# A 256-key threshold found by halving on ScalarE, modulation rows summed from 32 small units on VectorE, and single expert rows at the end

## The diff under test

- The 32 rounds are gone. VectorE turns each score into a sortable integer and splits it in a high and a low 16-bit half (7 operations of 128x1024). ScalarE halves for a threshold 16 times in the high half, VectorE joins the halves (3 operations), and ScalarE halves 16 times more. Each halving is a `Sign` over 128x1024 with a sum and two operations on 128x1, each waiting for the one before. They stand behind the copies out of the projection jobs, one or two to a job. VectorE then marks the keys over the threshold, and the first ones equal to it, in nine operations (a scan among them) spread over five levels of the first pair of the triangular inverse.
- All four modulation rows are summed by VectorE in the projections, from 32 units of 128 x 4 x 256 (512 KB), laid out by the host so that each partition reads 4 KB in one piece, in three slots that GpSimd fills by DMA; 6 units stand ahead of the first convolution and up to 5 behind each. Nothing of it is left on GpSimd or in the delta net.
- `x_own` is loaded once the selection is done, since its tile is the halvings' scratch.
- In the experts the last four slots are parts of one instead of two. The last two are gathered as u halves and then v halves. ScalarE makes the diagonals of the part before ahead of the next gelu, VectorE weighs it ahead of the last dot product. The last result is taken from PSUM half by half, the first half added and stored from GpSimd.

```diff
-        def row_weigh_dve(dve, step, n, kc):
-
-            w = weights(dve, ROWS0 + n)
-            if n == kc == 0:
+        def row_unit_dve(dve, step, u):
+
+            r, block, x = u // 8, u // 2 % 4, u % 2
+            acc = rows[:, r, block * ROW_W:(block + 1) * ROW_W]
+            if u == 0:
                 dve.wait_ge(rows_in, 16)
-            ins = dve.scalar_tensor_tensor(out=row_half(n), in0=w[:, kc, :], scalar=c_sb[:, kc:kc + 1],
-                                           in1=row_half(n), op0=ALU.mult, op1=ALU.add)
-            if kc < KC - 1:
-                step(ins)
-            else:
-                ins.then_inc(row_sum, 1)
-
-        def gate2_pool(pool, step):
-            pool.wait_ge(bg_in, 16)
-            pool.wait_ge(ada_mm, STAGES)
-            for n, src in enumerate(gate2_segs):
-                if n:
-                    pool.wait_ge(g2_sum, n)
-                if n == 1:
-
-                    pool.wait_ge(first_mm, 5)
-                    pool.memset(rows[:, 0:ROW_G2, :], 0.0).then_inc(rows_clear, 1)
-                if n == 2:
+            dve.wait_ge(unit_in[u % 3], 16 * (u // 3 + 1))
+            for i in range(KC // 2):
+                kc = KC // 2 * x + i
+                ins = dve.scalar_tensor_tensor(out=acc, in0=row_slots[u % 3][:, i, :], scalar=c_sb[:, kc:kc + 1],
+                                               in1=acc, op0=ALU.mult, op1=ALU.add)
+                if i < KC // 2 - 1:
+                    step(ins)
+                else:
+                    ins.then_inc(row_sum, 1)
+            dve.wait_ge(row_sum, u + 1)
+
+        def row_units_pool(pool):
+            for u in range(UNITS):
+                if u == UNITS // 4:
 
                     pool.wait_ge(proj_mm, KV0)
                     pool.memset(raw[:, H4:, 0:HIST], 0.0).then_inc(raw_pad, 1)
-                pool.dma_start(g2_slot, src).then_inc(g2_in, 16)
-                acc = rows[:, ROW_G2, n * G2_W:(n + 1) * G2_W]
-                pool.wait_ge(g2_in, 16 * (n + 1))
-                for kc in range(KC):
-                    step(pool.tensor_scalar(g2_slot[:, kc, :], g2_slot[:, kc, :], c_sb[:, kc:kc + 1], None, ALU.mult))
-                    ins = pool.tensor_tensor(acc, acc, g2_slot[:, kc, :], ALU.add)
-                    if kc < KC - 1:
-                        step(ins)
-                    else:
-                        ins.then_inc(g2_sum, 1)
+                if u >= 3:
+                    pool.wait_ge(row_sum, u - 2)
+                pool.dma_start(row_slots[u % 3], w_rows[u]).then_inc(unit_in[u % 3], 16)
...
-        TOPK_ROUNDS = (6, 10, 3, 3, 3, 3, 3, 1, 0, 0)
-        assert 8 * sum(TOPK_ROUNDS) == TOPK
-
-        def topk_dve(dve, step, n):
-
-            for _ in range(n):
-                step(dve.max(top8[:, :], score))
-                step(dve.match_replace(out=score, in_to_replace=top8[:, :], in_values=score, imm_value=TAKEN))
-
-        def selected_dve(dve, step):
-
-            step(dve.tensor_scalar(score, score, TAKEN / 2, MASKED, ALU.is_gt, ALU.mult))
-            dve.tensor_tensor(dm, score, distm[:, :], ALU.add).then_inc(dm_done, 1)
-
-
+        KEY_BITS = 16
+        KEY_TOP = float(2 ** KEY_BITS)
+        CUTS = 2 * KEY_BITS
+        CUTS_AFTER = {n: 1 for n in range(1, KV0)}
+        CUTS_AFTER.update({KV0 + n: 2 for n in range(16)})
+        CUTS_AFTER.update({KV0 + 6: 1, KV0 + 7: 0})
+        assert sum(CUTS_AFTER.values()) == CUTS
+        assert sum(m for n, m in CUTS_AFTER.items() if n <= KV0 + 6) == KEY_BITS
+
+        def keys_split_dve(dve, step):
+
+            bits, tmp, lo = score.bitcast(U32), key_tmp.bitcast(U32), key_lo.bitcast(U32)
+            step(dve.tensor_scalar(tmp.bitcast(I32), score.bitcast(I32), 31, None, ALU.arith_shift_right))
+            step(dve.tensor_scalar(tmp, tmp, 0x80000000, None, ALU.bitwise_or))
+            step(dve.tensor_tensor(tmp, tmp, bits, ALU.bitwise_xor))
+            step(dve.tensor_scalar(lo, tmp, 0xffff, None, ALU.bitwise_and))
+            step(dve.tensor_scalar(tmp, tmp, KEY_BITS, None, ALU.logical_shift_right))
+            step(dve.tensor_copy(key_hi, tmp))
+            dve.tensor_copy(key_lo, lo).then_inc(key_ready, 1)
+
+        def keys_join_dve(dve, step):
+
+            dve.wait_ge(cut_step, 3 * KEY_BITS)
+            dve.wait_ge(key_ready, 1)
+            step(dve.tensor_scalar(key_hi, key_hi, C_HI, KEY_TOP, ALU.subtract, ALU.mult))
+            step(dve.tensor_tensor(key_hi, key_hi, key_lo, ALU.add))
+            dve.tensor_scalar(key_hi, key_hi, -1.0, KEY_TOP, ALU.max, ALU.min).then_inc(key_ready, 1)
+
+        def cut_act(act, i):
+
+            t = C_LO if i >= KEY_BITS else C_HI
+            k = i % KEY_BITS
+            if k == 0:
+                act.wait_ge(key_ready, i // KEY_BITS + 1)
+            if i:
+                act.wait_ge(cut_step, 3 * i)
+            act.activation(key_tmp, key_hi, ACT.Sign, scale=-1.0, bias=t, accum_out=C_SUM).then_inc(cut_step, 1)
+            act.wait_ge(cut_step, 3 * i + 1)
+            act.activation(C_DIR, C_SUM, ACT.Sign, scale=-1.0, bias=C_HALF).then_inc(cut_step, 1)
+            act.wait_ge(cut_step, 3 * i + 2)
+            act.activation(t, C_DIR, ACT.Relu, scale=2.0 ** (KEY_BITS - 2 - k), bias=t).then_inc(cut_step, 1)
+
+        def selected_dve(dve, step, part):
+
+            if part == 0:
+                dve.wait_ge(cut_step, 3 * CUTS)
+                step(dve.tensor_scalar(key_lo, key_hi, C_LO, None, ALU.is_gt))
+                step(dve.tensor_reduce(C_NEED, key_lo, AX.X, ALU.add))
+            elif part == 1:
+                step(dve.tensor_scalar(C_NEED, C_NEED, -1.0, float(TOPK), ALU.mult, ALU.add))
+                step(dve.tensor_scalar(key_tmp, key_hi, C_LO, None, ALU.is_equal))
+            elif part == 2:
+                step(dve.tensor_tensor_scan(score, key_tmp, key_tmp, 0.0, ALU.add, ALU.max))
+            elif part == 3:
+                step(dve.scalar_tensor_tensor(out=key_tmp, in0=score, scalar=C_NEED, in1=key_tmp, op0=ALU.is_le,
+                                              op1=ALU.mult))
+                step(dve.scalar_tensor_tensor(out=key_lo, in0=key_lo, scalar=-1.0, in1=key_tmp, op0=ALU.add,
+                                              op1=ALU.add))
+            else:
+                dve.scalar_tensor_tensor(out=dm, in0=key_lo, scalar=-MASKED, in1=distm[:, :], op0=ALU.mult, op1=ALU.add
+                                         ).then_inc(key_ready, 1)
+
+        SELECT_PARTS = 5
...
                 if (p, l) == (0, 2):
-                    selected_dve(dve, step)
 
                     dve.wait_ge(l2_mm, H4 + 1)
                     step(dve.memset(state, 0.0))
-                if l < LEVELS:
-                    at = ROWS_STEP * (LEVELS * p + l - ROWS_FROM)
-                    for i in range(max(at, 0), min(at + ROWS_STEP, KC * N_ROWS)):
-                        row_weigh_dve(dve, step, i // KC, i % KC)
+                if p == 0 and LEVELS - SELECT_PARTS <= l < LEVELS:
+                    selected_dve(dve, step, l - LEVELS + SELECT_PARTS)
...
+                if c == 0:
+
+                    act.wait_ge(row_sum, UNITS)
...
+        SINGLES = 4
+        SPLIT = 2
+        parts = [range(j, j + PART) for j in range(0, NJ - SINGLES, PART)]
+        parts += [range(j, j + 1) for j in range(NJ - SINGLES, NJ)]
...
-                pool.indirect_dma_start(
-                    out=ring[j % RING], out_offset=None, in_=uv_tab[:, :],
-                    in_offset=bass.IndirectOffsetOnAxis(ap=idx[:, j:j + 1], axis=0)).then_inc(row_in[j % RING], 16)
+                row = bass.IndirectOffsetOnAxis(ap=idx[:, j:j + 1], axis=0)
+                if j < NJ - SPLIT:
+                    pool.indirect_dma_start(out=ring[j % RING], out_offset=None, in_=uv_tab[:, :], in_offset=row
+                                            ).then_inc(row_in[j % RING], 16)
+                else:
+                    row = bass.IndirectOffsetOnAxis(ap=half_idx[:, 0, j - NJ + SPLIT:j - NJ + SPLIT + 1], axis=0)
+                    pool.indirect_dma_start(out=ring[j % RING][:, 0:D], out_offset=None, in_=half_rows, in_offset=row
+                                            ).then_inc(row_in[j % RING], 16)
+            for n in range(SPLIT):
+                row = bass.IndirectOffsetOnAxis(ap=half_idx[:, 1, n:n + 1], axis=0)
+                pool.indirect_dma_start(out=ring[(NJ - SPLIT + n) % RING][:, D:2 * D], out_offset=None, in_=half_rows,
+                                        in_offset=row).then_inc(late_v[n], 16)
+
+        def finish_pool(pool):
+            o = slice(0, HALF)
+            pool.wait_ge(y_vec, 1)
+            pool.tensor_tensor(junk[0][:, o], y_dve[:, o], x_own[:, o], ALU.add).then_inc(y_step, 1)
+            pool.wait_ge(y_step, 1)
+            pool.dma_start(out[:, o], junk[0][:, o]).then_inc(out_out[0], 16)
...
+                if j >= NJ - SPLIT:
+                    pe.wait_ge(late_v[j - NJ + SPLIT], 16)
                 for hf in range(2):
```

(118 more changed lines are left out.)

29 lines of the change are left out of this document (12 added, 17 removed).

## The program it belongs to

```python
sh1, sc1, g1, sh2, sc2, g2 = split(silu(c) @ w_ada + b_ada, 6)
h = modulate(rms(x), sh1, sc1)
aq, akv, iq, ik, iw, bq, bk, bv, bz, ba, bb = split(h @ w_in, offsets)
# attention: the indexer scores all keys, each query keeps its 256 best (the lowest index first among equals)
score = einsum('bqhs,bqh->bqs', relu(iq @ ik), iw) * idx_scale
_, sel = top_k(where(causal, score, -inf), 256)
ya = softmax(q @ k[sel] * scale - slopes * dist) @ k[sel] @ w_uv
# gated delta net: causal convolution of 4 taps, chunks, a triangular inverse, a recurrence
yb = gated_deltanet(bq, bk, bv, bz, ba, bb, ...)
x = x + g1 * (concat([ya, yb]) @ w_out)
h = modulate(rms(x), sh2, sc2)
# peer: 8 heads pick 16 of 16,384 experts each: 128 rows of u and v for every token
act = gelu(einsum('tpkd,td->tpk', u_tab[expert], h)) * gate
x = x + g2 * einsum('tpk,tpkd->td', act, v_tab[expert])
```

## Where the time went without the edit

| what | value |
|---|---|
| median of 3 runs | 937.59 us (935.19 to 940.33) |
| the profiled execution's own time | 937.17 us |
| its span on the slowest core (core 7) | 934.8 us |
| spans of the 8 cores | 925.2 to 934.8 us |
| mean granted TensorE clock, by core | 0.900 to 0.914 |
| busy: PE, DVE, ACT, POOL | 729.3, 566.4, 265.0, 325.2 us |
| DMA share, 600 to 900 us | 0.99, at 333 to 335 GB/s |
| DMA share, 200 to 500 us | 0.05 to 0.35 |
| PE busy, 100 to 150 / 150 to 200 / 200 to 250 us | 41.8 / 42.6 / 50.0 us |
| PE busy, 250 to 300 / 300 to 350 / 350 to 400 us | 42.7 / 46.4 / 44.8 us |

### One profiled run, no edit

The page is one execution under the profiler, slowest core; times in us unless marked ns, Lnnn a source line. Parts: engine busy times, 40 slices in busy tenths (PEclk is TensorE's granted clock), DMA queues, the critical chain, the costliest instruction groups (busy, mean ns, idle before and its releaser), DMA issues.

```text
span 934.8 us, 9269 instructions; the slowest of 8 cores (925.2 to 934.8 us)
## 1 busy us (share of the span) xinstructions
PE 729.3 (78%) x3114; PEld 458.0 (49%) x3114; DVE 566.4 (61%) x1183; ACT 265.0 (28%) x610; POOL 325.2 (35%) x377
## 2 busy tenths in 40 slices
PE   3589696999979999799999778767656657576665
PEld 1585443445469989797757723222222223232222
DVE  1553889967367888884417395565647474744433
ACT  4424342235435343214423212121212112121110
POOL 5003556744255564630001333333332324244310
PEclk9799898999979898989999977888897979799999
DMA  8986410050140232224035999999999999999993
GB/s 240 334 246 185 131 45 23 23 158 1 40 140 2 91 121 77 81 91 173 1 135 184 311 337 330 334 336 336 339 331 331 329 341 335 333 331 339 331 333 114
DMA packets 43618, 193.79 MB, mean 207 GB/s; under 512 B 4786, under 2 KB 5042, under 8 KB 25907
## 3 DMA queue, kind: packets, MB, share of 16 engines
q0 software_dynamic: 19584, 138.42, 44.3%
q1 hardware_dynamic: 23988, 54.79, 18.4%
HBM read 192.67 MB, written 0.52 MB: 207 GB/s over the span
## 4 chain that ended last, share of the span: by engine, by line
PE 44%; DMA 27%; DVE 19%; issue 4%; ACT 4%; POOL 1%; another core or an unknown queue 0%; SPq 0%; DVEq 0%; POOLq 0%; ACTq 0%
DMA arena<-uv_tab,idx 25%; PE pair L1901 9%; PE pair L1678 8%; PE pair L1222 4%; PE pair L1201 4%; PE pair L1634 3%; PE pair L553 3%; DVE arena L810 2%; DVE own_rows L661 2%; DVE top L809 2%; DMA arena<-x 2%; DVE arena L730 2%; PE pair L1524 2%; DVE arena L1776 1%; PE pair L1477 1%
## 5 line engine op out<-in xcount | busy, mean ns | idle before, releaser
L1678 PE MATMUL pair<-arena,diag 128*128 128x512 f32 x512 | 266.4, 675 | 128.3 <-ACT diag L1705 128.2
L1618 POOL DMA_INDIRECT arena<-uv_tab,idx x128 | 133.3, 1042 | 351.8 <-PE pair L1678 232.4
L1776 DVE CUSTOM_DVE_ANT_0 arena<-arena 128x1024 f32<-128x1024 f32 x128 | 155.4, 1223 | 163.6 <-DMA arena<-uv_tab,idx 163.4
L1678 PEld LDWEIGHTS pair<-arena,diag 128*128 128x128 f32 x512 | 106.1, 215 | 288.0 <-ACT diag L1705 171.9
L1901 PE MATMUL pair<-arena 128*128 128x512 f32 (+1 forms) x368 | 143.0, 547 | 0.0
L1139 POOL TENSOR_TENSOR arena<-arena,level 128x512 f32<-128x512 f32 x56 | 79.1, 1437 | 99.9 <-PE pair L1201 56.2
L1714 ACT ACTIVATE gel<-dots 128x2 f32<-128x2 f32 x64 | 13.0, 203 | 314.1 <-DVE dots L1776 314.1
L1901 PEld LDWEIGHTS pair<-arena 128*128 128x128 f32 x368 | 65.5, 194 | 70.5 <-issue 70.5
L686 POOL TENSOR_SCALAR arena<-arena,c_sb 128x128 f32<-128x128 f32 x64 | 45.5, 711 | 50.5 <-DMA arena<-w_ada 45.0
L1201 PE MATMUL pair<-arena 128*128 128x64 f32 x384 | 50.5, 283 | 11.2 <-DVE arena L969 5.7
L1201 PEld LDWEIGHTS pair<-arena 128*128 128x128 f32 x384 | 48.2, 201 | 14.2 <-DVE arena L973 6.4
(11 more groups left out here) (278 smaller groups left out, 940.1 us busy)
## 6 DMA issues: line engine op xcount, KB each, us to landing
arena<-w_in SPq DMA_DIRECT2D x6, 2048.0 KB, 12.4
arena<-w_ada SPq DMA_DIRECT2D x6, 2048.0 KB, 10.1
arena<-w_mod SPq DMA_DIRECT2D x8, 1024.0 KB, 33.0
arena<-w_query SPq DMA_DIRECT2D x4, 2048.0 KB, 11.2
arena<-x SPq DMA_DIRECT2D x2, 2048.0 KB, 15.1
arena<-w_ada POOLq DMA_DIRECT2D x8, 512.0 KB, 5.1
arena<-w_out SPq DMA_DIRECT2D x2, 2048.0 KB, 8.9
arena<-uv_tab,idx POOLq DMA_INDIRECT x128, 23.9
```

Source lines behind the costliest of these rows:

```text
L1618: pool.indirect_dma_start(out=ring[j % RING], out_offset=None, in_=uv_tab[:, :], in_offset=bass.IndirectOffsetOnAxis(ap=idx[:, j:j + 1], a ...
L1678: ins = pe.matmul(bank(hf), diag[j % 4][:, :], uv[:, D + hf * HALF:D + (hf + 1) * HALF], start=(j == 0), stop=(j == NJ - 1))
L1776: dve.tensor_tensor_reduce(out=junk[j % 2], in0=uv[:, 0:D], in1=h2, scale=1.0, scalar=0.0, op0=ALU.mult, op1=ALU.add, accum_out=dots[:, j: ...
```

## A guess before measuring

Three stretches before the gather set the gain; the gather, its DMA queues 0.99 busy, keeps its length and starts earlier. 937.6 - 12 (projections) - 8 (delta net) - 6 (end) = 911.6 us; predicted 912 us, range 899 to 930.

## Measured

The edit saved 0.83% of the run time.

On the same chip the changed kernel takes 929.43 us (median of 5 runs, 927.25 to 932.04) against 937.59 us (median of 5); the ratio of the means is 0.9917, with a 95% interval of 0.9888 to 0.9945. It is 8.2 us faster; 25.6 us were forecast.

What follows compares the result with a forecast made beforehand.

Steps and rivals of the forecast that it cites:

- The delta net: Delta net: the 48 weighing steps leave VectorE, some 19 us of chain; TensorE becomes the limit; net 8 us shorter.
- The end of the experts: After the last dot product: 16 matmul records of four rows, 7.1 us, shrink to about one row; net 6 us.
- The projections: Stretch before the triangular inverse: VectorE reaches the first convolution some 20 us earlier; net 12 us shorter.
- both waits of TensorE: Projections: waits for the keys' norm and the first convolution's squares, 15.6 us together, should nearly go.
- TensorE is full behind those two waits: Projections: past the keys' norm and first convolution's squares TensorE has no idle time, so no more gain is available.
- gave back 3 us for the halvings: Projections: 32 halvings on ScalarE, perhaps 2 us each, delay some copies or the last convolution; 3 us lost.
- The rival named in the prediction: Projections: dependent ScalarE halvings with Sign/Silu table loads exceed 3 us each, hold TensorE 35 us; 945 us; slower: 0.06.

## Afterwards

### Why the prediction was wrong

The direction was right and so were the sizes of two of the three terms, one of them partly by luck. It forecast 912 us, 25.6 us less than before; 929.43 us were measured, a gain of 8.2 us, just inside the edge of the stated range of 899 to 930 us. That it lies inside is owed to the width of the range and not to the sum.

- **The delta net, forecast 8 us shorter because VectorE stops holding TensorE up: 8.6 us measured.** The mechanism gives some 6 of them. The 48 weighing steps leave VectorE, which was busy for 17.5 of 20 us and is for 11.5 us after; TensorE gets 181 instead of 170 matmuls into 20 us at the same clock, and its idle time over the delta net falls from 12.3 to 6.0 us. The other 2 us or so are luck: six of eight cores before had stretches at a lower granted clock (0.83 or 0.91) in the middle of the delta net, and none had after. The two cores before without them were only 1 to 3 us slower there than nearly all cores after. The selection puts three operations of VectorE on the chain (2.6, 1.3 and 2.2 us), within what was allowed for it.
- **The end of the experts, forecast 6 us shorter: 7.2 us measured** from the expert search to the end, and 7.5 us when the old end was put back alone.
- **The projections, forecast 12 us shorter: 5.4 us longer.** This is the step that failed. Its first half held: the first convolution started 15 to 21 us earlier (20 us were forecast), both waits of TensorE that it named (8.2 us for the keys' norm, 7.4 us for the first convolution's squares) were gone, and a threshold halving on ScalarE cost 1.92 us (2 us estimated). What failed is the step that TensorE is full behind those two waits. The sum gave back 3 us for the halvings and had no term at all for the 26 weight units and their loads that now stand on VectorE between and behind the convolutions, nor for what waits behind them.

**The main cause of the measured outcome** is VectorE's program order in the projections. Four of the new weight units (each a 512 KB load and four operations of 0.5 us) stand ahead of the third piece of the gates, an operation of 0.2 us. They and a load that one of them waits for take 13.1 us; ScalarE, which needs the gate piece, waits 18 to 21 us for it, with it stand the copies and the squares, and TensorE idles 12.5 to 16.0 us, as much as the change had freed. Further on ScalarE waits 7.0 us for the last unit, and TensorE 5.5 us behind it. So the triangular inverse, with which the projections end, starts 5.4 us later than before the change. With the gate piece alone moved ahead of the units it starts 8.5 us earlier on one chip and 7.8 us on another. The second cause is the units' loads: each slot is refilled only once it is free, three slots are in use, and the transfer takes 4.7 us at the median and took 8.7 us when it was issued 3.6 us behind a 2 MB weight transfer. With all but the first three loads left out as well the inverse starts 6.9 us earlier still. Together that is some 15 of the 17 us that the forecast missed.

**The rival named in the prediction**, that the dependent chain of halvings with table loads holds ScalarE, was wrong in its mechanism: no table load stands at a halving. With 2 halvings instead of 32 the inverse starts 5.8 us earlier while the gate piece is misplaced, but only 1.2 us earlier once it stands right.

The kernel's time did not follow the projections: on the chip where both ran, the kernel with the gate piece moved took 923.46 us against 921.65 us, though its median core was 8.1 us faster. In the profiled execution two of its cores ran the delta net at a lower granted clock and took 8 to 10 us longer there. Part of a full gain of 26 us might have gone the same way.

### What to carry to other kernels

When work moves to an engine whose busy time falls, its sum says little: look in that engine's program for every short operation that another engine waits for, and ask what now stands ahead of it, with the waits of that work counted too. A line that a diff doesn't touch can be the one that becomes late. And where small loads refill a slot only after its use, put their landing time, at the worst moment of the other queues, into the sum.

### What the runs showed of the hardware

TensorE's clock in the delta net. With the gate piece moved ahead of the units, on a chip other than that of the main comparison, core 0 and then core 2 of the same execution show the following. The columns are the stretch of 20 us, its length, busy time and instructions of PE, PEld (weight loads), DVE, ACT and POOL, TensorE's granted clock, DMA share, GB/s:

```profile
302.00:322.00 20.00, 20.00 (x152) 19.74 (x152) 9.52 (x20) 10.27 (x24) 13.32 (x10) 0.81 0.08 27
342.00:362.00 20.00, 20.00 (x153) 19.74 (x152) 9.03 (x23) 8.51 (x21) 11.63 (x10) 0.81 0.00 1
...
302.00:322.00 20.00, 20.00 (x182) 20.00 (x182) 12.40 (x30) 8.23 (x23) 12.66 (x11) 1.00 0.01 2
342.00:362.00 20.00, 20.00 (x182) 20.00 (x181) 10.70 (x26) 9.20 (x25) 8.74 (x8) 1.00 0.01 2
```

A granted clock of 0.81, between the two levels of 1.2 and 2.4 GHz, leaves 152 matmuls in 20 us instead of 182, and the delta net of such cores takes 167 to 170 us instead of 160 us. From 262 to 282 us, ahead of these stretches, TensorE had been busy for 19.1 of 20 us on core 0, at a granted clock of 0.53. Cores 0 and 1 had it here, and cores 2 to 7 in an execution of the same kernel on another chip; in the changed kernel's profiled executions no core stood at 0.81 through the delta net. The Trainium skill, "TensorE: Matmul & The Clock Gate", section "Seeing it yourself", tells of a limit at 13/16 of the clock that takes a whole die once three of its cores run dense matmuls. The level agrees (0.81), and so does the second die in the other execution; that two cores of a die had it and its other two did not, in both, differs from the page. A lower clock also comes in pairs of cores (0 and 1, 2 and 3, 4 and 5, 6 and 7): in seven executions of the kernel before on one chip both cores of each pair had a mean granted clock of 0.871 to 0.886, or both had 0.904 to 0.918. Whether a fuller TensorE in the delta net brings it about was not isolated.

The same kernel can also differ by more than a change is worth between chips: the kernel before took 937.59, 950.67 and 953.3 us, and the ratio of the change was 0.9917 on one and 0.9676 on another. Why is open.
